# Gate and up tiles of a feed-forward layer taken through the k tiles together, alternating between two PSUM banks

## The chip, the cores and the metric

The kernel runs on one core of one Trainium2 chip. What counts is the device time of one execution in microseconds (us), the median of the runs shown. TensorE (PE) does the matmuls, and its weight loads stand apart as PEld; VectorE is DVE, ScalarE is ACT, GpSimd is POOL, SyncE is SP, which issues the DMA transfers.

## The reference: what is computed

Two transformer blocks, one after the other, on one sequence of 512 positions and 1024 channels, each two layers deep. A layer of the first block holds two feed-forward layers (before and after a mixing layer and a cross attention), a layer of the second block holds one: six feed-forward layers in all. Each is

```python
def swiglu(h, w_gate, w_up, w_down):
    return (jax.nn.silu(h @ w_gate) * (h @ w_up)) @ w_down
```

on the RMS-normed input, with 2816 hidden channels, and is added to the residual. Everything is float32.

## The kernel before, in words

**Layout and precision.** Activations lie transposed: 128 channels on the partitions, 512 positions along them. A weight matrix comes in tiles of 1024 x 128 (8 k tiles of 128 x 128). To hold float32 accuracy with the faster fp32r format, each operand is split into a rounded part and the rest: ACT rounds a weight tile (`w_hi`, L831, `round_weights`) and DVE subtracts (`w_lo`, L1149, `rest_of_weights`). A product takes three matmuls for each k tile, hi x hi (L419), hi x lo of the activation (L420) and lo x hi (L421), all into one PSUM bank: 24 matmuls of 128 x 512 for one weight tile. That is `chunk`.

**The ring.** There are four slots (`RING = 4`) of raw weights, of `w_hi` and `w_lo`, and of PSUM banks. Tile number n uses slot and bank n % 4. SP loads a raw tile when the tile four places earlier has been split; ACT rounds it as soon as the raw tile is there and PE is done with the tile before it in that slot (semaphore `tiles`, raised by the last matmul of a tile); DVE then writes `w_lo` and raises `split`. When DVE has read a bank, it raises `taken`. `chunk` waits for `split` of its own tile and for `taken` of its bank.

**A feed-forward layer** (`ffn` of each engine) goes in three groups of 8, 8 and 6 hidden tiles (`F_GROUPS`). For each hidden tile a gate tile and an up tile of weights follow each other in the ring (slots 0 and 1, then 2 and 3); then the group's part of the down projection runs as 8 chunks (`fn` k tiles each: 8, 8 or 6) over the hidden tiles `h_hi`, `h_lo`. The first two pairs of the first group (`first_two`, written out before the loop) stand apart; the loop over the others is L476 to L478.

**What DVE and ACT do for a pair.** After a gate tile: ACT rounds the slot's next weights (L831), DVE writes their rest (L1149), then takes the gate bank (L1206, `gate`), and ACT computes the tanh of it (L851). After an up tile: DVE takes the up bank (L1210), multiplies (L1213, which needs the tanh, and L1214); ACT rounds the up slot's next weights and the product (L854); DVE writes the rest of the up slot's weights (L1149) and then the rest of the product (`h_lo`, L1153), which raises `f_ready`. In code:

```python
def up(b4, j, f_at, h_at):
    v.wait_ge(tiles, 4 * b4 + j + 1)
    tt(up_t, bank[j][:, :], rstd[:, :], ALU.mult).then_inc(taken, 1)
    v.wait_ge(f_tanh, F_TILES * f + f_at + 1)
    chain.done(v, stt(gate_t, tanh_t, 1.0, gate_t, ALU.add, ALU.mult))
    tt(gate_t, gate_t, up_t, ALU.mult).then_inc(f_prod, 1)
    rest_of_weights(b4, j)
    v.wait_ge(f_rounded, F_TILES * f + f_at + 1)
    rest(tile(h_hi, h_at), tile(h_lo, h_at), gate_t, 1.0, f_ready)
```

The first down chunk of a group waits for `f_ready` of the group's last two hidden tiles, one just before each of its last two k tiles (L414, L415).

Of the kernel before, what the change touches and what calls it, by code (L numbers as in the profile page):

```python
# [32 lines left out]
P = 128  # L33
S = 512
D = 1024
F = 2816
KT = D // P
NQ = S // P
MEM = 256
RING = 4  # L40
# [113 lines left out]
def two_blocks(nc, A, out):  # L154
    ctx = ExitStack()
    with ctx:
        def sb(name, shape, dt=F32):
            return ctx.enter_context(nc.sbuf_tensor(name, shape, dt))

        def sem(name):  # L160
            return ctx.enter_context(nc.semaphore(name))
# [3 lines left out]
        w_hi, w_lo = sb("w_hi", [P, RING, CH], F32R), sb("w_lo", [P, RING, CH], F32R)  # L165
# [7 lines left out]
        with ExitStack() as operands:  # L173
            u_hi, u_lo, h_hi, h_lo = (
                operands.enter_context(nc.sbuf_tensor(n, [P, KT * S], F32R)) for n in ("u_hi", "u_lo", "h_hi", "h_lo"))
        spare = sb("spare", [P, 4 * KT * S])
        U_HI, U_LO, H_HI = 0, KT, 2 * KT
        bank = [ctx.enter_context(nc.psum_tensor(f"bank{i}", [P, S], F32)) for i in range(8)]
# [104 lines left out]
        split = sem("split")  # L283
        tiles = sem("tiles")
        taken = sem("taken")
# [115 lines left out]
        def _(pe):  # L401
            mm = nc.tensor.matmul

            def chunk(b4, j, rhs_hi, rhs_lo, kn=KT, last=None, n=S, ks=None):


                at = 4 * b4 + j
                ks = ks or range(kn)
                if ks[0] == 0:
                    pe.wait_ge(split, at + RING + 1)  # L410
                    pe.wait_ge(taken, at + 1)
                s = j % RING
                for k in ks:
                    if last is not None and k >= kn - 2:  # L414
                        pe.wait_ge(last[0], last[1] - (kn - 1 - k))  # L415
                    w = slice(k * P, (k + 1) * P)
                    r = slice(k * n, (k + 1) * n)
                    o = bank[s][:, 0:n]
                    mm(o, w_hi[:, s, w], rhs_hi[:, r], start=k == 0, stop=False)  # L419
                    mm(o, w_hi[:, s, w], rhs_lo[:, r], start=False, stop=False)  # L420
                    ins = mm(o, w_lo[:, s, w], rhs_hi[:, r], start=False, stop=k == kn - 1)  # L421
                if ks[-1] == kn - 1:
                    ins.then_inc(tiles, 1)

            def stat(q):

                pe.wait_ge(sq_sum, 8 * q)
                for t in range(NQ):
                    ins = mm(bank[7][:, t:t + 1], sumsq[:, t * P:(t + 1) * P], one, start=True, stop=True)
                if q == 8:  # L430
                    for t in range(NQ):
                        ins = mm(bank[7][:, NQ + t:NQ + t + 1], j_sum[:, t * P:(t + 1) * P], one, start=True, stop=True)
                ins.then_inc(stat_mm, 1)

            def spread(q):

                pe.wait_ge(stat_diag, q + 1)
                mm(bank[7][:, :], ones, diag, start=True, stop=True).then_inc(stat_bc, 1)

            def first_two(b4, q, j, **kw):  # L440

                last = (u_ready, 8 * q + 8)
                if j == 0:
                    pe.wait_ge(u_ready, 8 * q + 6)
                chunk(b4, j, u_hi, u_lo, last=last if j == 0 else None)
                if j == (1 if q == 8 else 0) and q:
                    stat(q)
                if j == 1 and q and q != 8:
                    spread(q)

            def result_transpose(k):

                pe.wait_ge(z_rounded, k + 1)
                if k >= 2:
                    pe.wait_ge(x_set, 16 + k - 1)
                for t in range(NQ):
                    ins = nc.tensor.transpose(bank[4 + k % 2][:, t * P:(t + 1) * P], z_in[:, k * S + t * P:k * S + (t + 1) * P], ident)
                ins.then_inc(x_tr, 1)

            def ffn(b4, q, f, end=False):  # L460
                for g, (f0, fn) in enumerate(F_GROUPS):
                    if g == 0:
                        if not q:
                            for k in range(KT):
                                pe.wait_ge(u_ready, k + 1)
                                chunk(b4, 0, u_hi, u_lo, ks=range(k, k + 1))
                        for j in range(0 if q else 1, 4):
                            first_two(b4, q, j)
                            if not q and j == 1:
                                pe.wait_ge(par_in_set, 16 * 15)  # L470
                                for t in range(3):
                                    ins = nc.tensor.transpose(bank[6][:, t * P:(t + 1) * P], par_in[:, t * P:(t + 1) * P], ident)
                                ins.then_inc(par_tr, 1)
                            if not q and j == 2:
                                spread(0)
                    with pe.Fori(1 if g == 0 else 0, fn // 2) as i:  # L476
                        for j in range(4):
                            chunk(b4 + i, j, u_hi, u_lo)  # L478
                    b4 = b4 + fn // 2
                    pe.wait_ge(f_ready, F_TILES * f + f0 + fn - 2)  # L480
                    if end and g == len(F_GROUPS) - 1:
                        for k in range(KT):
                            chunk(b4, k, h_hi, h_lo, kn=fn, last=(f_ready, F_TILES * f + (f0 + fn)) if k == 0 else None)
                            if k >= 2:
                                result_transpose(k - 2)
                        result_transpose(6)
                        result_transpose(7)
                        continue
                    with pe.Fori(0, 2) as i:
                        for j in range(4):  # L490
                            chunk(b4 + i, j, h_hi, h_lo, kn=fn,
                                  last=(f_ready, F_TILES * f + (f0 + fn)) if j == 0 else None)
                    b4 = b4 + 2
# [34 lines left out]
            for k in range(KT):  # L528
                if k >= 4:
                    pe.wait_ge(x_set, k - 3)  # L530
                for t in range(NQ):
                    ins = nc.tensor.transpose(bank[4 + k % 4][:, t * P:(t + 1) * P],
                                              x_in[:, t * D + k * P:t * D + (k + 1) * P], ident)
                ins.then_inc(x_tr, 1)

            for l in range(2):
                L = l * (N_L1 // 4)
                ffn(L, 4 * l, 2 * l)


                b4, q, r0 = L + O_MIX // 4, 4 * l + 1, ROPES * l
                N0 = 4 * b4
                for c in range(len(IN1)):
# [7 lines left out]
                    if p == 1:  # L551
                        pe.wait_ge(taken, N0 + 2 + RING)
                        for t in range(NQ):
                            ins = nc.tensor.transpose(bank[7][:, 4 * t:4 * t + 4], w_idx_t[0:4, t * P:(t + 1) * P],
                                                      const[0:4, C_ID:C_ID + 4])
# [34 lines left out]
                for i in range(32 + LAG + 2):  # L590
# [20 lines left out]
                    if i == 11:  # L611
                        pe.wait_ge(ln_sq, 2 * l + 2)
                        for t in range(NQ):
                            for c in range(2):
                                ins = mm(bank[2][:, t:t + 1], y_buf[c][:, t * P:(t + 1) * P], one, start=c == 0, stop=c == 1)
# [10 lines left out]
                b4, q = L + O_WQ // 4, 4 * l + 2  # L626
                for c in range(8):
# [4 lines left out]
                    if 2 <= c < 6:  # L632
                        r = c - 2
# [3 lines left out]
                        for k in range(2):  # L637
                            for t in range(2):
                                ins = nc.tensor.transpose(bank[S_BANK[r % 2]][:, (2 * k + t) * P:(2 * k + t + 1) * P],
                                                          mem_in[:, t * D + (2 * r + k) * P:t * D + (2 * r + k + 1) * P], ident)  # L640
# [4 lines left out]
                b4 = L + O_KV // 4 + 2  # L645
# [10 lines left out]
                for i in range(16 + LAG + 2):  # L656
                    if i < 16:
# [3 lines left out]
                        for c in range(2):  # L661
                            ins = mm(bank[S_BANK[i % 3]][:, 0:MEM], qx[:, (2 * h + c) * S + t * P:(2 * h + c) * S + (t + 1) * P],  # L662
                                     km[:, (2 * h + c) * MEM:(2 * h + c + 1) * MEM], start=c == 0, stop=c == 1)
# [7 lines left out]
                    if n >= 5 and n % 4 == 1:  # L671
                        h = n // 4 - 1
                        pe.wait_ge(t_set, s0 + 4 * h + 4)
                        for d in range(2):
                            if 2 * h + d >= 3:
                                pe.wait_ge(o_ready, PV1 * l + 4 + 2 * h + d - 2)
                            for j in range(2):
                                ins = mm(bank[(2 * h + d + 1) % 3][:, :], vm[:, j * D + (2 * h + d) * P:j * D + (2 * h + d + 1) * P],  # L678
                                         ptx[h % 2][:, j * S:(j + 1) * S], start=j == 0, stop=j == 1)
# [4 lines left out]
            for l in range(2):  # L684
# [86 lines left out]
                for i in range(16 + LAG + 2):  # L771
                    if i < 16:
# [3 lines left out]
                        for j in range(2):  # L776
                            rows = slice(64 * j, 64 * j + 64)
                            ins = mm(bank[D_BANK[i % 2][j]][:, 0:P * (t + 1)], dq_t[rows, h * S + t * P:h * S + (t + 1) * P],
                                     dk_t[rows, h * S:h * S + P * (t + 1)], start=True, stop=True)
# [7 lines left out]
                    if n >= 5 and n % 4 == 1:  # L787
# [4 lines left out]
                        for j in range(NQ):  # L792
                            ins = mm(bank[2][:, j * P:S], dv_t[:, j * S + h * P:j * S + (h + 1) * P],
                                     d_pt[h % 2][:, j * S + j * P:(j + 1) * S], start=j == 0, stop=j == NQ - 1)
# [8 lines left out]
                b4 = L + O2_OUT // 4  # L803
# [12 lines left out]
                ffn(L + O2_FFN // 4, 9 + 2 * l, 4 + l, end=l == 1)  # L816

            stat(12)


# [973 lines left out]
```

## Time and profile before

| | |
|---|---|
| three timed runs | 3859.05, 3860.78, 3864.07 us; median 3860.78 |
| span of the profiled execution | 3862.4 us; no other time is given for this execution, and its span lies between the timed runs |
| TensorE busy | 3745.0 us, 97% of the span |
| DVE, ACT, POOL busy | 54%, 32%, 15% of the span |
| granted TensorE clock | full in most of the 40 slices |
| DMA | 318.71 MB, mean 83 GB/s |

The busy share of an engine is an average over the whole program. Matmuls are pipelined, so the length of one (some 0.39 us) is more than the distance from its start to the start of the next (some 0.23 us); the distance is what a matmul costs. The idle time at the end of a row is that of the engine just before it, with what ended it.

### The profile page before, as it was taken

What the parts mean: (1) busy time and instruction counts of PE and PEld (TensorE: products, weight loads), DVE (VectorE), ACT (ScalarE), POOL (GpSimd) and SP (SyncE); (2) the same over time, 40 slices, a digit from 0 to 9 for tenths busy, and PEclk for the clock granted to TensorE, in tenths of its full rate; (3) what the DMA queues carried; (4) which work ended last, traced back from release to release, by engine and by line L of the source; (5) the groups of instructions that cost most, each with busy time, mean ns of one, the idle gap of its engine ahead of it and who ended that gap; (6) DMA issues with size and microseconds to landing.
All of it is one profiled execution on the core that took longest, in us unless ns stands there. A gap on an engine that the chain in (4) does not pass through costs nothing.

```text
span 3862.4 us, 45781 instructions
## 1 busy us (share of the span) xinstructions
PE 3745.0 (97%) x16046; PEld 2897.6 (75%) x16046; DVE 2075.7 (54%) x3062; ACT 1222.6 (32%) x1789; POOL 572.4 (15%) x404
## 2 busy tenths in 40 slices
PE   8999988999999999999899999999899999999998
PEld 6887664777888788766578788877578877767887
DVE  5445596546444644559755544454664454465444
ACT  4223244333222322224434222232432232242222
POOL 0001182202000200027320200040020011020002
PEclk9999998999999999999899999999899999989999
DMA  5332220232332333222123233332033333213332
GB/s 149 93 94 75 69 71 28 82 104 82 98 93 83 102 93 93 78 71 66 39 77 109 77 93 95 87 90 67 26 101 95 93 87 88 70 39 93 93 94 64
DMA packets 623314, 318.71 MB, mean 83 GB/s; under 512 B 22448, under 2 KB 621384, under 8 KB 623176
## 3 DMA queue, kind: packets, MB, share of 16 engines
q1 hardware_dynamic: 623176, 316.89, 28.5%
q8 instruction: 84, 1.38, 0.1%
q14 instruction: 54, 0.44, 0.0%
HBM read 314.75 MB, written 2.10 MB: 82 GB/s over the span
## 4 chain that ended last, share of the span: by engine, by line
PE 86%; DVE 9%; ACT 2%; issue 2%; POOL 1%; DMA 0%; POOLq 0%; DVEq 0%; ACTq 0%; SPq 0%
PE bank L419 26%; PE bank L421 26%; PE bank L420 26%; DVE w_lo L1149 1%; DVE mem L1339 1%; PE bank L586 1%; DVE small L1338 1%; PE bank L513 1%; PE bank L596 1%; PE bank L678 1%; DVE mem L1331 1%; DVE spare L1629 1%; DVE mem L1158 1%; PE bank L662 1%; PE bank L567 1%
## 5 line engine op out<-in xcount | busy, mean ns | idle before, releaser
L831 ACT ACTIVATE w_hi<-raw 128x1024 fp32r<-128x1024 f32 x608 | 644.5, 1060 | 1930.5 <-PE bank L421 1929.3
L419 PE MATMUL bank<-u_hi,w_hi 128*128 128x512 f32 x3072 | 1243.6, 405 | 3.7 <-DVE u_lo L1153 2.0
L421 PE MATMUL bank<-u_hi,w_lo 128*128 128x512 f32 x3072 | 1220.5, 397 | 0.0
L420 PE MATMUL bank<-u_lo,w_hi 128*128 128x512 f32 x3072 | 1213.6, 395 | 0.0
L1149 DVE TENSOR_TENSOR w_lo<-raw,w_hi 128x1024 fp32r<-128x1024 f32 x608 | 812.3, 1336 | 725.2 <-ACT w_hi L831 724.6
L419 PEld LDWEIGHTS bank<-u_hi,w_hi 128*128 128x128 f32 x3072 | 580.2, 189 | 167.0 <-issue 24.0
L420 PEld LDWEIGHTS bank<-u_lo,w_hi 128*128 128x128 f32 x3072 | 580.2, 189 | 146.7 <-issue 9.0
L421 PEld LDWEIGHTS bank<-u_hi,w_lo 128*128 128x128 f32 x3072 | 579.4, 189 | 142.6
L419 PE MATMUL bank<-h_hi,w_hi 128*128 128x512 f32 (+1 forms) x1696 | 647.0, 381 | 2.1 <-DVE h_lo L1153 2.1
L421 PE MATMUL bank<-h_hi,w_lo 128*128 128x512 f32 (+1 forms) x1696 | 642.7, 379 | 0.0
L420 PE MATMUL bank<-h_lo,w_hi 128*128 128x512 f32 (+1 forms) x1696 | 639.9, 377 | 0.0
L419 PEld LDWEIGHTS bank<-h_hi,w_hi 128*128 128x128 f32 x1696 | 318.9, 188 | 69.3 <-DVE h_lo L1153 4.7
L421 PEld LDWEIGHTS bank<-h_hi,w_lo 128*128 128x128 f32 x1696 | 319.1, 188 | 66.7
L420 PEld LDWEIGHTS bank<-h_lo,w_hi 128*128 128x128 f32 x1696 | 319.0, 188 | 66.7 <-issue 1.0
L1678 POOL MEMSET mem<- 128x512 f32 x12 | 6.3, 527 | 2408.1 <-DVE x L1192 2408.1
L1192 DVE SCALAR_TENSOR_TENSOR x<-bank,x 128x512 f32 (+1 forms) x192 | 132.4, 690 | 408.4 <-PE bank L421 408.3
L1210 DVE TENSOR_TENSOR mem<-bank,rstd 128x512 f32<-128x512 f32 x132 | 91.2, 691 | 332.7 <-PE bank L421 332.7
L1739 POOL TENSOR_TENSOR mem<-mem,spare 128x512 f32<-128x512 f32 x120 | 176.1, 1498 | 99.2 <-ACT spare L959 98.7
L1675 POOL TENSOR_TENSOR mem<-mem 128x512 f32<-128x512 f32 x96 | 181.2, 1888 | 7.5
L1153 DVE SCALAR_TENSOR_TENSOR u_lo<-x,par,u_hi (+1 forms) x96 | 151.5, 1578 | 10.2 <-ACT u_hi L835 10.0
L851 ACT ACTIVATE mem<-mem 128x512 f32<-128x512 f32 x126 | 79.7, 633 | 238.3 <-DVE mem L1206 238.3
L1674 POOL TENSOR_TENSOR mem<-x 128x512 f32 x96 | 123.8, 1290 | 111.5 <-DVE x L1192 99.4
(198 smaller groups left out, 2405.3 us busy)
## 6 DMA issues: line engine op xcount, KB each, us to landing
raw<-in_w_in SPq DMA_DIRECT2D x92, 512.0 KB, 3.7
raw<-in_ffn_w_gate SPq DMA_DIRECT2D x88, 512.0 KB, 3.8
raw<-in_ffn_w_up SPq DMA_DIRECT2D x88, 512.0 KB, 3.8
raw<-in_ffn_w_down SPq DMA_DIRECT2D x64, 512.0 KB, 3.9
raw<-in_w_gate SPq DMA_DIRECT2D x44, 512.0 KB, 3.8
raw<-in_w_up SPq DMA_DIRECT2D x44, 512.0 KB, 3.8
raw<-in_w_out SPq DMA_DIRECT2D x32, 512.0 KB, 3.9
raw<-in_xa_wkv SPq DMA_DIRECT2D x32, 512.0 KB, 3.9
```

What stands on the lines that cost most here:

```text
L419: mm(o, w_hi[:, s, w], rhs_hi[:, r], start=k == 0, stop=False)
L420: mm(o, w_hi[:, s, w], rhs_lo[:, r], start=False, stop=False)
L421: ins = mm(o, w_lo[:, s, w], rhs_hi[:, r], start=False, stop=k == kn - 1)
L831: a(w_hi[:, j, :], raw[:, j, :], ACT.Copy).then_inc(rounded, 1)
L851: a(tanh_t, gate_t, ACT.Tanh, scale=0.5).then_inc(f_tanh, 1)
L1149: tt(w_lo[:, j, :], raw[:, j, :], f32(w_hi[:, j, :]), ALU.subtract).then_inc(split, 1)
L1153: stt(dst_lo, src, scale, f32(dst_hi), ALU.mult, ALU.subtract).then_inc(e, 1)
L1192: stt(tile(x, k), bank[j][:, :], factor, tile(x, k), ALU.mult, ALU.add).then_inc(taken, 1)
L1210: tt(up_t, bank[j][:, :], rstd[:, :], ALU.mult).then_inc(taken, 1)
L1674: chain.done(pool, tt(square, tile(x, k), tile(x, k), ALU.mult))
L1675: tt(sumsq, sumsq, square, ALU.add).then_inc(sq_sum, 1)
L1739: tt(conv[n % 2], conv[n % 2], tap_t[n % 4], ALU.add).then_inc(tap_added, 1)
```

## The change: what it does

A new function `chunk_pair` takes the place of two calls of `chunk`, in the loop over the gate and up tiles only. It waits for `split` and `taken` of the second tile of the pair (the counts include the first), and goes through the k tiles once, with each of the three kinds of matmul done for the gate bank and then for the up bank. The last matmul of either bank raises `tiles`. The pairs before the loop, the down projection, all other layers, and every other engine's program stay as they are.

```diff
+            def chunk_pair(b4, j, rhs_hi, rhs_lo, kn=KT):
+
+                at = 4 * b4 + j
+                pe.wait_ge(split, at + 1 + RING + 1)
+                pe.wait_ge(taken, at + 1 + 1)
+                slots = (j % RING, (j + 1) % RING)
+                for k in range(kn):
+                    w = slice(k * P, (k + 1) * P)
+                    r = slice(k * S, (k + 1) * S)
+                    for s in slots:
+                        mm(bank[s][:, :], w_hi[:, s, w], rhs_hi[:, r], start=k == 0, stop=False)
+                    for s in slots:
+                        mm(bank[s][:, :], w_hi[:, s, w], rhs_lo[:, r], start=False, stop=False)
+                    for s in slots:
+                        ins = mm(bank[s][:, :], w_lo[:, s, w], rhs_hi[:, r], start=False, stop=k == kn - 1)
+                        if k == kn - 1:
+                            ins.then_inc(tiles, 1)
...
                     with pe.Fori(1 if g == 0 else 0, fn // 2) as i:
-                        for j in range(4):
-                            chunk(b4 + i, j, u_hi, u_lo)
+                        for j in (0, 2):
+                            chunk_pair(b4 + i, j, u_hi, u_lo)
```

PE at the end of the loop's body and the start of the down projection, before: bank3 holds the up tile of the body's second pair, bank2 (its gate tile) was finished 24 matmuls earlier.

```order
L419 MATMUL bank3<-u_hi,w_hi 128x512
L420 MATMUL bank3<-u_lo,w_hi 128x512
L421 MATMUL bank3<-u_hi,w_lo 128x512
L476 REGISTER_ALU
L476 COMPARE_AND_BRANCH
L489 UNCONDITIONAL_BRANCH [waits f_ready]
L489 ISA
L411 REGISTER_ALU [waits split]
L419 MATMUL bank0<-h_hi,w_hi 128x512 [waits taken]
```

The same place with the change (the new lines L435, L437 and L439 stand for L419 to L421):

```order
L435 MATMUL bank2<-u_hi,w_hi 128x512
L435 MATMUL bank3<-u_hi,w_hi 128x512
L437 MATMUL bank2<-u_lo,w_hi 128x512
L437 MATMUL bank3<-u_lo,w_hi 128x512
L439 MATMUL bank2<-u_hi,w_lo 128x512
L439 MATMUL bank3<-u_hi,w_lo 128x512
L494 REGISTER_ALU
L494 COMPARE_AND_BRANCH
L507 UNCONDITIONAL_BRANCH [waits f_ready]
L507 ISA
L411 REGISTER_ALU [waits split]
L419 MATMUL bank0<-h_hi,w_hi 128x512 [waits taken]
```

The gate tile's last matmul now stands one place before the up tile's last, not 24 places; the number of matmuls is the same.

PE at the start of the loop's body, where it is entered from the chunks written out before it, before:

```order
L421 MATMUL bank3<-u_hi,w_lo 128x512
L476 UNCONDITIONAL_BRANCH
L476 ISA
L411 REGISTER_ALU [waits split]
L419 MATMUL bank0<-u_hi,w_hi 128x512 [waits taken]
L420 MATMUL bank0<-u_lo,w_hi 128x512
L421 MATMUL bank0<-u_hi,w_lo 128x512
```

and with the change, where the waits for `split` and `taken` are for the second tile of the pair:

```order
L421 MATMUL bank3<-u_hi,w_lo 128x512
L494 UNCONDITIONAL_BRANCH
L494 ISA
L429 REGISTER_ALU [waits split]
L435 MATMUL bank0<-u_hi,w_hi 128x512 [waits taken]
L435 MATMUL bank1<-u_hi,w_hi 128x512
L437 MATMUL bank0<-u_lo,w_hi 128x512
```

The up tile's first matmul moved from the place after the gate tile's 24th to the one after its first, and its waits with it.

## Rows read from the trace of the kernel before

**Rows 1.** The page: busy time and instructions of TensorE; shares of the ending chain.

```profile
PE 3745.0 (97%) x16046; PEld 2897.6 (75%) x16046; DVE 2075.7 (54%) x3062; ACT 1222.6 (32%) x1789; POOL 572.4 (15%) x404
...
PE 86%; DVE 9%; ACT 2%; issue 2%; POOL 1%; DMA 0%; POOLq 0%; DVEq 0%; ACTq 0%; SPq 0%
```

**Rows 2.** Groups by line and form: matmul and weight load (count, busy, mean, idle before).

```profile
L420 PE MATMUL bank<-u_lo,w_hi 128*128 128x512 f32 x3072 | 1213.6, 395 | 0.0
...
L420 PEld LDWEIGHTS bank<-u_lo,w_hi 128*128 128x128 f32 x3072 | 580.2, 189 | 146.7 <-issue 9.0
```

**Rows 3.** Timeline at an up tile's end (start, length, instruction, idle before).

```profile
100.07 0.40 PE L421 MATMUL bank<-u_hi,w_lo 128*128 128x512 f32 x1
...
100.31 0.40 PE L419 MATMUL bank<-u_hi,w_hi 128*128 128x512 f32 x1
...
100.51 0.69 DVE L1210 TENSOR_TENSOR mem<-bank,rstd 128x512 f32<-128x512 f32 x1 [2.68 <-PE bank L421]
100.54 0.39 PE L420 MATMUL bank<-u_lo,w_hi 128*128 128x512 f32 x1
```

**Rows 4.** Timeline of TensorE in a stretch at half the granted clock.

```profile
468.74 0.63 PE L421 MATMUL bank<-u_hi,w_lo 128*128 128x512 f32 x1
469.17 0.63 PE L419 MATMUL bank<-u_hi,w_hi 128*128 128x512 f32 x1
```

**Rows 5.** Timeline at the end of a group of six feed-forward tiles.

```profile
357.67 0.39 PE L421 MATMUL bank<-u_hi,w_lo 128*128 128x512 f32 x1
...
358.10 1.06 ACT L831 ACTIVATE w_hi<-raw 128x1024 fp32r<-128x1024 f32 x1 [2.02 <-PE bank L421]
...
361.17 0.40 PE L421 MATMUL bank<-h_hi,w_lo 128*128 128x512 f32 x1
361.17 0.68 DVE L1153 SCALAR_TENSOR_TENSOR h_lo<-mem,h_hi 128x512 f32 x1
...
361.91 0.50 PE L419 MATMUL bank<-h_hi,w_hi 128*128 128x512 f32 x1 [0.34 <-DVE h_lo L1153]
```

**Rows 6.** Timelines of ACT and DVE: rounding a gate tile's weights, then the rest.

```profile
106.10 1.06 ACT L831 ACTIVATE w_hi<-raw 128x1024 fp32r<-128x1024 f32 x1 [2.82 <-PE bank L421]
...
107.20 1.22 DVE L1149 TENSOR_TENSOR w_lo<-raw,w_hi 128x1024 fp32r<-128x1024 f32 x1 [2.94 <-ACT w_hi L831]
```

**Rows 7.** Timeline of DVE, first feed-forward: both tiles of the pair finished.

```profile
47.91 1.22 DVE L1149 TENSOR_TENSOR w_lo<-raw,w_hi 128x1024 fp32r<-128x1024 f32 x1
...
49.65 0.68 DVE L1210 TENSOR_TENSOR mem<-bank,rstd 128x512 f32<-128x512 f32 x1
...
51.77 1.22 DVE L1149 TENSOR_TENSOR w_lo<-raw,w_hi 128x1024 fp32r<-128x1024 f32 x1
52.90 0.69 DVE L1153 SCALAR_TENSOR_TENSOR h_lo<-mem,h_hi 128x512 fp32r<-128x512 f32 x1
```

**Rows 8.** Timeline at the start of the first feed-forward's gate and up loop.

```profile
42.99 0.40 PE L421 MATMUL bank<-u_hi,w_lo 128*128 128x512 f32 x1
...
44.20 0.50 PE L419 MATMUL bank<-u_hi,w_hi 128*128 128x512 f32 x1 [0.81 <-DVE mem L1206]
...
46.18 1.22 DVE L1149 TENSOR_TENSOR w_lo<-raw,w_hi 128x1024 fp32r<-128x1024 f32 x1
```

**Rows 9.** Timelines of TensorE at three idle times (idle in the square brackets).

```profile
407.13 1.07 PE L509 MATMUL bank<-mem,const 64*64 64x512 f32 x2 [1.55 <-DVE mem L1158]
...
550.73 2.08 PE L509 MATMUL bank<-mem,const 128*128 128x512 f32 x2 [3.19 <-DVE mem L1158]
...
2564.25 1.87 PE L429 MATMUL bank<-const,mem 128*128 128x1 f32 x8 [3.10 <-POOL mem L1675]
```

**Rows 10.** Stretches after idle times: us, busy PE, PEld, DVE, ACT, POOL, PEclk, DMA, GB/s.

```profile
550.80:556.80 6.00, 6.00 (x12) 4.07 (x13) 5.83 (x10) 0.34 (x1) 3.91 (x4) 0.50 0.32 87
...
2564.60:2570.60 6.00, 6.00 (x23) 5.42 (x23) 0.67 (x4) 0.00 (x0) 1.81 (x2) 0.50 0.00 0
...
408.00:414.00 6.00, 6.00 (x26) 4.50 (x26) 2.08 (x3) 0.00 (x0) 1.67 (x1) 1.00 0.33 87
```

## The prediction, made before the run

> **What bounds the kernel now.** I read the page first: TensorE is busy for 3745.0 us of a span of 3862.4, and 86% of the chain that ended last is TensorE's [rows 1]. So the time changes only by what a matmul costs and by how long TensorE stands. Next the groups by line: L419, L420 and L421 have 3072 matmuls each on the activations `u`, and each matmul has a weight load of its own (3072 loads of 189 ns beside 3072 matmuls), with no idle time before the matmuls of L420 [rows 2]. Then the timeline, for the distance from start to start. In the down projection 15 matmuls lie between the starts at 357.67 and 361.17 [rows 5]: 3.50 / 15 = 0.2333 us each, and 0.70 us for the three of a k tile. All 5760 matmuls that change place cost this: a layer's loops hold 3 + 4 + 3 = 10 passes with two pairs of 48 matmuls each, and there are six layers. The question is whether alternation makes them cheaper, and what TensorE then waits for where each loop begins and ends.
>
> **The pace of the matmuls.** The kernel before changes its bank after every tile. At 100.07 an up tile ends (DVE takes its bank at 100.51), and the next tile's first matmul, into another bank, starts at 100.31, or 0.24 later; that matmul overwrites its bank where all later ones add to it, and its successor follows 0.23 later [rows 3]. If adding twice running to one bank cost time, the first distance would be shorter than 0.2333, and if the adding did, the second would be. Neither is, to the 0.01 us of the rows. Counts of matmuls, loads and columns stay the same. So I put alternation at nothing. The bounds: at half the granted clock, 1.2 GHz, the starts are 0.43 apart [rows 4]; half of that, 0.215, is what a matmul would cost if all that comes on top at 2.4 GHz went away, a gain of 5760 x (0.2333 - 0.215) = 105 us; at the other end the 0.24 of the bank change for every matmul costs 5760 x 0.0067 = 39 us. Both distances are one reading of 0.01 us from 0.2333, so I stay there.
>
> A further way in which order could matter: L419 and L420 of one tile use the same weights, stand next to each other before, and no longer do. The rows show no use made of it: L420 has a full load of 189 ns for every matmul, like the others [rows 2], and it follows L419 at the common pace [rows 3]. The Trainium skill (TensorE: Matmul & The Clock Gate, section "Step-by-step: what each phase is for") says that loading is apart from computing so that weights can be loaded once for repeated matmuls. By that rule the change would give up every such reuse; by the rows there is none to give up, and the sum holds nothing for it.
>
> **The end of each group: the main term.** Before, the gate tile is finished a whole tile (5.6 us) before the up tile, so the rounding of its slot's next weights, their rest, the taking of its bank and the tanh lie beside the up tile's matmuls. Now both end together, and DVE and ACT do all of it after the last matmul, in their old order. Let T be the start of the up tile's last matmul. The gate tile's last starts at T - 0.23. ACT starts rounding 0.43 after the start of a tile's last matmul (357.67 to 358.10 [rows 5]), so at T + 0.20; it takes 1.06, and DVE begins the rest of those weights 0.04 after that (106.10 + 1.06 to 107.20 [rows 6]), at T + 1.30. From there DVE has already done the whole sequence once with both tiles finished and no idle time of note: it begins the gate slot's weights at 47.91, takes the up bank at 49.65, begins the up slot's weights at 51.77, and ends `h_lo` at 52.90 + 0.69 = 53.59 [rows 7], 5.68 us in all. So `h_lo` ends at T + 6.98, and TensorE goes on 0.06 later (361.85 to 361.91 [rows 5]): T + 7.04. Before, that was 361.91 - 357.67 = T + 4.24.
>
> TensorE wants this tile for the last k tile of the first down chunk. With 8 k tiles that is at T + 0.23 + 7 x 0.70 = 5.13, with 6 at T + 0.23 + 5 x 0.70 = 3.73.
> - Groups of 8 (two in each of six layers, 12): before no wait, since 4.24 is under 5.13; now 7.04 - 5.13 = 1.91, and 0.11 for the slower first matmul after a wait (0.50 against 0.39 [rows 5]): 2.02. 12 x 2.02 = 24.2 us.
> - Groups of 6 (one in each layer, 6): before 4.24 - 3.73 = 0.51, now 3.31: 2.80 more. 6 x 2.80 = 16.8 us.
>
> All later work follows TensorE, so these waits are given back nowhere. The last group of the last layer has its own code, but the same waits.
>
> **The start of the first layer's loop.** There DVE is late with the setup. TensorE ends a tile with the matmul at 42.99 and goes on at 44.20, when the gate bank is free. The pair also needs the up tile's weights, whose rest DVE begins at 46.18 and ends at 47.40 [rows 8]; with 0.06, TensorE goes on at 47.46: 3.26 us more, once.
>
> **Inside the loops** I cost the new waits at nothing. The up slot's weights are ready at T + 1.30 + (51.77 + 1.22 - 47.91) = T + 6.38 [rows 7], and the pair that uses them starts when the other pair's 48 matmuls are through, at T + 48 x 0.2333 = T + 11.2: 4.8 us of cover, and were that gone, every us beyond it would count some 100 times. The banks are taken earlier still. SP's loads wait for the same `split`; a raw tile is wanted when the following pair of that slot ends, over 15 us later.
>
> **The clock.** Where TensorE stood for 3.19 us in a dense stretch, the granted clock was 0.50 for the following 6.00 us, and the same after 3.10 us; after 1.55 us it stayed at 1.00 [rows 9, 10]. (The 3.19 occurs twice; both times the clock fell.) The groups of 6 now stand for 7.04 - (0.23 + 14 x 0.2333 + 0.39) = 3.15 us, the first loop for 47.46 - 43.39 = 4.07: seven places. The groups of 8 stand for 1.75, near the 1.55: no fall. Some 6.2 us at half the clock do 3.1 us of work less: 7 x 3.1 = 21.7 us. Bounds: none falls, 0; the twelve fall too, 37 more.
>
> **Sum.** 24.2 + 16.8 + 3.3 + 21.7 = 66.0 us. The span of the profiled execution is 3862.4, which gives 3928.4; it is 1.6 over the median of the runs shown, so 3926.8 on that scale, say **3927**. A change of 0.2%, some 8 us, is about what a measurement of this kernel can tell from none.
>
> **The rivals.**
> - *The waits come, the clock does not fall* (or in a few of the places): 3927 - 22 = 3905. For it: the new waits are a little shorter than 3.19, and the rows have only three such cases, each followed by sparser work than a down chunk. Against: all three fell. 20%.
> - *The clock falls in the twelve groups of 8 as well:* 3927 + 37 = 3964. For it: 1.75 is beyond the 1.55 that did not do it. 10%.
> - *Faster: alternation takes away what a second addition to one bank costs,* at the 5760 matmuls. At the full 105 us the time is 3927 - 105 = 3822; it decides the sign once a matmul becomes cheaper by 66 / 5760 = 0.0115 us, that is below 0.222. For it: 0.2333 is more than half of 0.43, and the rows don't say what the surplus is. Against: the bank change in [rows 3] has the same distance. 6%; with a gain just about the loss, no change, another 3%.
> - *Cycling through the banks disturbs the stream and the clock falls inside the loops.* All 5760 matmuls at 0.43 would cost 5760 x 0.197 = 1130 us, and one loop in twenty 57 us: 3984 or more. Against: the bank change of [rows 3] shows no gap, and the loops run at full clock. 2%. The Trainium skill (same page, section "A second HAM failure mode: psum-queue depth-cycling") tells of a kernel that cycled through banks and lost throughput in this way; the trace before, which cycles through four, does not show it.
>
> **How the numbers follow.** The forecast (waits and some seven falls) has 59%. The range 3896 to 3964 takes in the case without falls less 9 us (the pace a reading's fraction better, or shorter waits) and the case with twelve more; some 15% lies outside, most of it below. Faster by over 0.2%: 6%, same 3%, slower 91%.
>
> **What would show it.** In the profile after: the distance between L435, L437 and L439 starts still 0.233 on average; a wait of TensorE for DVE `h_lo` before the last k tile of each group's first down chunk, idle some 1.75 us in 12 places and 3.15 in 6 (before, 0.34 in the groups of 6 alone [rows 5]); one wait of 4.07 for the first loop's weights; half-clock stretches after the long ones. A distance under 0.222, or no such waits, would make the prediction wrong.

## The result, and the profile after

| | before | with the change |
|---|---|---|
| median of the timed runs | 3861.01 us (3859.05 to 3864.07, 4 runs) | 3915.73 us (3910.10 to 3922.85, 4 runs) |
| span of the profiled execution | 3862.4 us | 3908.5 us |
| TensorE busy | 3745.0 us | 3752.6 us |
| TensorE idle for DVE `h_lo` | 2.1 us, 6 times | 39.5 us, 18 times |

The change makes the kernel slower: ratio 1.0137, 95% interval 1.0125 to 1.0149. That is 54.7 us, and by the interval 48 to 58. The forecast was 3927, with a range of 3896 to 3964.

The page of the kernel after, engines and the chain that ended last (by engine, then by line), to be held against [rows 1]:

```profile
PE 3752.6 (96%) x16046; PEld 2898.5 (74%) x16046; DVE 2077.1 (53%) x3062; ACT 1209.4 (31%) x1789; POOL 572.1 (15%) x404
...
PE 83%; DVE 10%; ACT 3%; issue 2%; POOL 1%; DMA 0%; DVEq 0%; POOLq 0%; ACTq 0%; SPq 0%
PE bank L419 14%; PE bank L421 13%; PE bank L420 13%; PE bank L437 11%; PE bank L435 11%; PE bank L439 11%; DVE w_lo L1167 2%; DVE mem L1357 1%; PE bank L604 1%; DVE small L1356 1%; PE bank L531 1%; ACT w_hi L849 1%; PE bank L614 1%; PE ban
```

TensorE's share of the chain went from 86% to 83%; its busy time did not fall. The new lines L435, L437 and L439 carry what L419 to L421 carried in the loops. Their groups by line and form, with the matmuls of the down projection:

```profile
L437 PE MATMUL bank<-u_lo,w_hi 128*128 128x512 f32 x1920 | 604.6, 396 | 0.0
L435 PE MATMUL bank<-u_hi,w_hi 128*128 128x512 f32 x1920 | 603.5, 395 | 2.6 <-DVE w_lo L1167 2.6
L439 PE MATMUL bank<-u_hi,w_lo 128*128 128x512 f32 x1920 | 603.3, 395 | 0.0
L419 PE MATMUL bank<-h_hi,w_hi 128*128 128x512 f32 x1440 | 577.8, 401 | 39.5 <-DVE h_lo L1171 39.5
```

A matmul of the new order has the same mean length, 395 to 396 ns, as one of the old (395 for L420 [rows 2]), and the three lines have one wait between them. The distance is the same too. These two rows of the timeline each hold the last two matmuls of a group's last pair (gate, then up), the second group of 8 and the group of 6 that follows it:

```profile
252.42 0.62 PE L439 MATMUL bank<-u_hi,w_lo 128*128 128x512 f32 x2
```

```profile
366.41 0.62 PE L439 MATMUL bank<-u_hi,w_lo 128*128 128x512 f32 x2
```

They are 113.99 us apart. Between them lie 8 down chunks of 24 matmuls and 6 pairs of 48, which is 480 matmuls, and one wait of the first kind shown below. In the kernel before, the same 480 matmuls lie between the last one of the second group's last up tile and that of the group of 6, at 357.67 [rows 5]:

```profile
245.67 0.40 PE L421 MATMUL bank<-u_hi,w_lo 128*128 128x512 f32 x1
```

That is 112.00 us without a wait, or 0.2333 each. The 1.99 us more are the wait's: 2.13 - 0.23 from start to start, and some 0.1 for the slower first matmul after it (0.50 against 0.39 long). So alternation gave nothing and took nothing; what changed is what TensorE waits for. Its waits by what they were for (total us, times, longest):

```profile
PE bank L419 <- DVE h_lo L1171: 39.5, 18, 3.1
...
PE bank L435 <- DVE w_lo L1167: 2.6, 1, 2.6
```

The 39.5 us are 12 idle times of 1.73 to 1.74 after groups of 8 and 6 of 3.13 after groups of 6 (20.8 and 18.8). One of each in TensorE's timeline, first after a group of 8:

```profile
121.15 0.39 PE L421 MATMUL bank<-h_hi,w_lo 128*128 128x512 f32 x1
123.28 0.50 PE L419 MATMUL bank<-h_hi,w_hi 128*128 128x512 f32 x1 [1.74 <-DVE h_lo L1171]
```

and after the group of 6, with the DVE instructions that end the wait:

```profile
370.14 0.40 PE L421 MATMUL bank<-h_hi,w_lo 128*128 128x512 f32 x1
...
371.79 1.22 DVE L1167 TENSOR_TENSOR w_lo<-raw,w_hi 128x1024 fp32r<-128x1024 f32 x1
...
372.93 0.68 DVE L1171 SCALAR_TENSOR_TENSOR h_lo<-mem,h_hi 128x512 f32 x1
...
373.67 0.80 PE L419 MATMUL bank<-h_hi,w_hi 128*128 128x512 f32 x1 [3.13 <-DVE h_lo L1171]
...
374.26 0.63 PE L420 MATMUL bank<-h_lo,w_hi 128*128 128x512 f32 x1
```

From start to start it is 123.28 - 121.15 = 2.13 and 373.67 - 370.14 = 3.53 us, where 0.23 is the common distance. Before, the groups of 8 had no such wait and those of 6 had one of 0.34 us idle [rows 5]. The chain that ended last, in order of time, runs through the place that the change opened (start, length, what):

```profile
366.57 0.24 PE bank L439
...
366.84 1.07 ACT w_hi L849
...
367.93 0.05 DVE w_lo L1167
...
369.07 0.70 DVE mem L1224
...
369.79 0.64 ACT mem L869
...
370.46 0.70 DVE mem L1231
```

It leaves TensorE at the gate tile's last matmul, and goes through ACT's rounding of the gate slot's next weights, the rest of them on DVE, the gate bank, the tanh and the product: the work that lay beside the up tile's matmuls before.

### The profile page after: what moved, and what is told of

Its sections match the earlier page's. It is cut to its first block, busy times and chain, and to the rows that moved or that the text cites. A ratio compares the mean times of both kernels' runs of the same rounds, so it can differ in the third digit from the quotient of the medians.

```text
span 3908.5 us, 45541 instructions
## 1 busy us (share of the span) xinstructions
PE 3752.6 (96%) x16046; PEld 2898.5 (74%) x16046; DVE 2077.1 (53%) x3062; ACT 1209.4 (31%) x1789; POOL 572.1 (15%) x404
## 4 chain that ended last, share of the span: by engine, by line
PE 83%; DVE 10%; ACT 3%; issue 2%; POOL 1%; DMA 0%; DVEq 0%; POOLq 0%; ACTq 0%; SPq 0%
PE bank L419 14%; PE bank L421 13%; PE bank L420 13%; PE bank L437 11%; PE bank L435 11%; PE bank L439 11%; DVE w_lo L1167 2%; DVE mem L1357 1%; PE bank L604 1%; DVE small L1356 1%; PE bank L531 1%; ACT w_hi L849 1%; PE bank L614 1%; PE bank L696 1%; DVE h_lo L1171 1%
## 5 line engine op out<-in xcount | busy, mean ns | idle before, releaser
L419 PE MATMUL bank<-h_hi,w_hi 128*128 128x512 f32 (+1 forms) x1696 | 651.0, 384 | 39.5 <-DVE h_lo L1171 39.5
L421 PE MATMUL bank<-h_hi,w_lo 128*128 128x512 f32 (+1 forms) x1696 | 644.2, 380 | 0.0
L420 PE MATMUL bank<-h_lo,w_hi 128*128 128x512 f32 (+1 forms) x1696 | 641.7, 378 | 0.0
L435 PE MATMUL bank<-u_hi,w_hi 128*128 128x512 f32 x1920 | 603.5, 395 | 2.6 <-DVE w_lo L1167 2.6
L437 PE MATMUL bank<-u_lo,w_hi 128*128 128x512 f32 x1920 | 604.6, 396 | 0.0
L439 PE MATMUL bank<-u_hi,w_lo 128*128 128x512 f32 x1920 | 603.3, 395 | 0.0
L419 PE MATMUL bank<-u_hi,w_hi 128*128 128x512 f32 x1152 | 483.0, 419 | 2.9 <-DVE u_lo L1171 2.0
L421 PE MATMUL bank<-u_hi,w_lo 128*128 128x512 f32 x1152 | 459.1, 398 | 0.0
L420 PE MATMUL bank<-u_lo,w_hi 128*128 128x512 f32 x1152 | 458.7, 398 | 0.0
L435 PEld LDWEIGHTS bank<-u_hi,w_hi 128*128 128x128 f32 x1920 | 360.9, 188 | 90.4 <-issue 3.0
L439 PEld LDWEIGHTS bank<-u_hi,w_lo 128*128 128x128 f32 x1920 | 360.7, 188 | 88.8
L437 PEld LDWEIGHTS bank<-u_lo,w_hi 128*128 128x128 f32 x1920 | 360.7, 188 | 87.0
L419 PEld LDWEIGHTS bank<-h_hi,w_hi 128*128 128x128 f32 x1696 | 320.3, 189 | 112.1 <-DVE h_lo L1171 47.4
L421 PEld LDWEIGHTS bank<-h_hi,w_lo 128*128 128x128 f32 x1696 | 320.2, 189 | 67.3
L420 PEld LDWEIGHTS bank<-h_lo,w_hi 128*128 128x128 f32 x1696 | 320.7, 189 | 66.5 <-issue 1.0
L419 PEld LDWEIGHTS bank<-u_hi,w_hi 128*128 128x128 f32 x1152 | 219.5, 191 | 81.7 <-issue 24.2
L420 PEld LDWEIGHTS bank<-u_lo,w_hi 128*128 128x128 f32 x1152 | 219.5, 191 | 57.2 <-issue 9.0
L421 PEld LDWEIGHTS bank<-u_hi,w_lo 128*128 128x128 f32 x1152 | 218.8, 190 | 53.9
```

What stands on the lines that cost most here:

```text
L435: mm(bank[s][:, :], w_hi[:, s, w], rhs_hi[:, r], start=k == 0, stop=False)
L437: mm(bank[s][:, :], w_hi[:, s, w], rhs_lo[:, r], start=False, stop=False)
L439: ins = mm(bank[s][:, :], w_lo[:, s, w], rhs_hi[:, r], start=False, stop=k == kn - 1)
```

## The experiments

Each was timed beside the kernel before on the same chip; ratios are to it, with a 95% interval. There the kernel before took 3864.26 us (median of 29 runs, beside the first four experiments) and 3865.5 (23 runs, beside the last four), where it took 3861.01 above: so an experiment is to be judged by its ratio, and a forecast in us by its ratio to 3861. Edits are against the change, except where the kernel before is named; `...` stands for lines left out. Theory A is that the time goes where the last pair of a group is finished on DVE and ACT with both tiles done at once; theory B, the rival, that alternating between two banks costs time at every pair.

### Alternation kept, the last pair of each group apart

```diff
-                    with pe.Fori(1 if g == 0 else 0, fn // 2) as i:
+                    apart = 1
+                    with pe.Fori(1 if g == 0 else 0, fn // 2 - apart) as i:
                         for j in (0, 2):
                             chunk_pair(b4 + i, j, u_hi, u_lo)
+                    if apart:
+                        chunk_pair(b4 + fn // 2 - 1, 0, u_hi, u_lo)
+                        for j in (2, 3):
+                            chunk(b4 + fn // 2 - 1, j, u_hi, u_lo)
```

> Edit: only the last pair of each group goes back to one tile after the other; 102 of the 120 pairs still alternate. Theory A (the time is lost where DVE and ACT finish the last pair of a group with both tiles done at once, 18 places): those 18 waits go back to what they were before, and what is left is the longer wait at the first loop, 3.3 us and a clock fall there of some 1.7: 3861 + 5 = 3866 us, with alternating matmuls at 0.2333 us. Theory B (alternation itself costs time in each pair, 55 us over 120 pairs): 102 / 120 of it stays, 3861 + 47 = 3908 us.

Measured: 3866.97 us, ratio 1.0012 (1.0002 to 1.0022). Theory A gave 3866 (1.0013), theory B 3908 (1.0122). 102 of 120 pairs alternate, and the loss is gone but for some 5 us. Where that lies, the timeline of this kernel shows, at the first layer's loop:

```profile
44.25 0.40 PE L421 MATMUL bank<-u_hi,w_lo 128*128 128x512 f32 x1
48.80 1.22 PE L435 MATMUL bank<-u_hi,w_hi 128*128 128x512 f32 x2 [4.15 <-DVE w_lo L1172]
```

TensorE stands for 4.15 us there, for the up tile's weights, where the kernel before stood for 0.81 [rows 8]. The first matmuls after it are slow; the granted clock is 0.50 in this stretch, in the columns of [rows 10]:

```profile
47.70:54.40 6.70, 5.60 (x13) 4.45 (x14) 6.57 (x9) 3.65 (x5) 0.00 (x0) 0.50 0.60 171
```

### The same, and the first layer's first pass apart

```diff
-                    with pe.Fori(1 if g == 0 else 0, fn // 2) as i:
+                    start = 1 if g == 0 else 0
+                    if g == 0 and not q:
+                        for j in range(4):
+                            chunk(b4 + 1, j, u_hi, u_lo)
+                        start = 2
+                    with pe.Fori(start, fn // 2 - 1) as i:
...
```

> Edit: as the run with the last pair apart, and in the first layer the first pass of the first loop also goes one tile after the other; 100 of 120 pairs alternate. Theory A: nothing of the loss is left, 3861 us, within 0.2% of the kernel before, and TensorE waits at that place as long as before (0.8 us idle). Theory B: 100 / 120 of 55 us, 3861 + 46 = 3907 us.

Measured: 3861.02 us, ratio 1.0001 (0.9992 to 1.0010). Nothing of the loss is left, with 100 of 120 pairs alternating. TensorE's waits for `h_lo` are those of the kernel before:

```profile
PE bank L419 <- DVE h_lo L1179: 2.1, 6, 0.3
```

So the first loop's wait was the rest, and theory B, which gave 3907 (1.0119), has fallen.

### No alternation, but both tiles ending together

The edit is against the kernel before.

```diff
...
+                for t, s in enumerate(slots):
+                    at = 4 * b4 + j + t
+                    pe.wait_ge(split, at + RING + 1)
+                    pe.wait_ge(taken, at + 1)
+                    for k in range(kn):
...
+                        mm(bank[s][:, :], w_hi[:, s, w], rhs_hi[:, r], start=k == 0, stop=False)
+                        mm(bank[s][:, :], w_hi[:, s, w], rhs_lo[:, r], start=False, stop=False)
+                        if k < kn - 1:
+                            mm(bank[s][:, :], w_lo[:, s, w], rhs_hi[:, r], start=False, stop=False)
+                for s in slots:
+                    mm(bank[s][:, :], w_lo[:, s, w], rhs_hi[:, r], start=False, stop=True).then_inc(tiles, 1)
```

> Edit: no alternation. Each pair runs its gate tile and then its up tile, with the waits of each, but the gate tile's last matmul is held back to stand just before the up tile's last. Theory A: the waits at the ends of the groups are those of the change, 2.1 us after each group of 8 and 3.5 us after each group of 6 from start to start, 41 us in all, and some five clock falls of 1.7 us; no longer wait at the first loop: 3861 + 49 = 3910 us. Theory B: without alternation the time is that of the kernel before, 3861 us.

Measured: 3914.49 us, ratio 1.0135 (1.0119 to 1.0152), against 1.0137 for the change. Its waits:

```profile
PE bank L419 <- DVE h_lo L1170: 39.5, 18, 3.1
```

The same 39.5 us in the same number of places, 18, without alternation. The granted clock fell after four of the six long waits. With the change, the kernel before and the two runs above, all four combinations are there: what loses the time is that both tiles end together, and only in a group's last pair.

### The change, with the product ahead of the weights on DVE and ACT

In the loops DVE takes both banks, makes the product and `h_lo`, and only then the rest of the two slots' weights; ACT does the tanh before the gate slot's rounding and the product's rounding before the up slot's.

```diff
...
                         for jj in range(2):
-                            rest_of_weights(b4 + i, 2 * jj)
                             gate(b4 + i, 2 * jj, i * 2 + (f0 + jj))
-                            up(b4 + i, 2 * jj + 1, i * 2 + (f0 + jj), i * 2 + jj)
+                            up(b4 + i, 2 * jj + 1, i * 2 + (f0 + jj), i * 2 + jj, weights=False)
+                            rest_of_weights(b4 + i, 2 * jj)
+                            rest_of_weights(b4 + i, 2 * jj + 1)
```

> Edit: the change with another order on DVE and ACT in the loops: the banks, the tanh and the product come first, the next weights of both slots after it. Theory A: h_lo of the last pair then ends 4.5 us after the start of the up tile's last matmul, not 7.0, so the groups of 8 wait for nothing and the groups of 6 some 0.3 us more than before; with the first loop's 5 us that is 3861 + 7 = 3868 us. Theory B: all 120 pairs alternate, so the loss of 55 us stays, 3916 us.

Measured: 3871.99 us, ratio 1.0023 (1.0015 to 1.0032); theory A gave 3868 against 3861, or 1.0018. All 120 pairs alternate and all end together, and most of the loss is gone, because the queue behind the last matmul is shorter. DVE's timeline at the same group of 6, whose last matmul starts at 364.06 here:

```profile
364.26 0.69 DVE L1233 TENSOR_TENSOR mem<-bank,rstd 128x512 f32<-128x512 f32 x1 [4.51 <-PE bank L439]
...
366.37 0.69 DVE L1241 TENSOR_TENSOR mem<-mem 128x512 f32<-128x512 f32 x1
368.01 0.69 DVE L1180 SCALAR_TENSOR_TENSOR h_lo<-mem,h_hi 128x512 f32 x1 [0.95 <-ACT h_hi L880]
368.62 2.35 DVE L1176 TENSOR_TENSOR w_lo<-raw,w_hi 128x1024 fp32r<-128x1024 f32 x2
```

`h_lo` ends at 368.70, 4.64 after that start, where the change has 373.61 - 366.64 = 6.97. The expectation said 4.5. TensorE's wait is left in the groups of 6 alone:

```profile
PE bank L419 <- DVE h_lo L1180: 4.8, 6, 0.8
```

What remains, some 9 us by the ratio, is mostly the first loop: TensorE stands for 4.1 us there, and half clock follows as in the first run.

### The two kinds of group apart

First the groups of 6, then the groups of 8, have their last pair one tile after the other; the rest is the change.

```diff
+                    apart = int(fn == 6)
-                    with pe.Fori(1 if g == 0 else 0, fn // 2) as i:
+                    with pe.Fori(1 if g == 0 else 0, fn // 2 - apart) as i:
...
+                    if apart:
+                        chunk_pair(b4 + fn // 2 - 1, 0, u_hi, u_lo)
+                        for j in (2, 3):
+                            chunk(b4 + fn // 2 - 1, j, u_hi, u_lo)
```

Groups of 6 apart:

> Edit: the last pair of the groups of 6 goes one tile after the other again; the groups of 8 stay as in the change. Theory A with the clock (waits of 3.5 us from start to start make the granted clock fall, those of 2.1 don't): 12 x 2.0 = 24 us and the first loop's 5, 29 us over the kernel before, a ratio of 1.0075, with no half-clock stretch after the groups of 8. Were the falls as likely there, 12 x 1.7 = 20 us more, 1.0127.

Measured: 3890.75 us, ratio 1.0073 (1.0058 to 1.0087), on the forecast of 1.0075. After the groups of 8 the granted clock stays full. The waits (12 of 1.73 to 1.74 us, and 0.34 after the groups of 6 as before), and one such stretch, in the columns of [rows 10]:

```profile
PE bank L419 <- DVE h_lo L1176: 22.8, 18, 1.7
...
124.90:128.30 3.40, 3.40 (x15) 2.76 (x16) 1.92 (x2) 1.06 (x1) 0.00 (x0) 1.00 0.57 154
```

Groups of 8 apart (the same edit with `fn == 8`):

> Edit: the last pair of the groups of 8 goes one tile after the other again; the groups of 6 stay as in the change. Theory A with the clock: 6 x 2.8 = 17 us, five or six falls of 3.4 us at half clock, that is 1.7 us each or 9 us, and the first loop's 5: 31 us over the kernel before, 1.0080. If the falls cost nothing: 22 us, 1.0057.

Measured: 3892.01 us, ratio 1.0082 (1.0068 to 1.0096), on the 1.0080 with clock falls; the 1.0057 without them lies outside the interval. The clock fell after four of the six waits. The waits, and stretches after the first two, both after an idle time of 3.13 us:

```profile
PE bank L419 <- DVE h_lo L1176: 18.8, 6, 3.1
...
370.40:373.80 3.40, 3.40 (x15) 2.77 (x16) 2.02 (x3) 1.79 (x2) 1.16 (x2) 1.00 0.41 120
1267.00:1270.00 3.00, 2.99 (x7) 2.41 (x8) 0.91 (x2) 1.30 (x2) 0.43 (x1) 0.50 0.44 131
```

### Work put into the wait

The first two down chunks of each group run up to their last k tile, and then both last k tiles; once on the kernel before, once on the change (in the last layer's own code too, which is left out here).

```diff
...
-                    with pe.Fori(0, 2) as i:
+                    ready = (f_ready, F_TILES * f + (f0 + fn))
+                    for ks in (range(fn - 1), range(fn - 1, fn)):
+                        for j in range(2):
+                            chunk(b4, j, h_hi, h_lo, kn=fn, last=ready if j == 0 else None, ks=ks)
+                    for j in (2, 3):
+                        chunk(b4, j, h_hi, h_lo, kn=fn)
+                    with pe.Fori(1, 2) as i:
                         for j in range(4):
-                            chunk(b4 + i, j, h_hi, h_lo, kn=fn,
-                                  last=(f_ready, F_TILES * f + (f0 + fn)) if j == 0 else None)
+                            chunk(b4 + i, j, h_hi, h_lo, kn=fn)
```

On the kernel before:

> Edit: the kernel before, with the first two down chunks of each group run up to their last k tile, and only then both last k tiles. The second chunk's matmuls cover the wait for the last hidden tile. Theory A: the wait after the groups of 6 (0.51 us and a slower first matmul, 0.61) goes, 6 x 0.6 = 3.7 us, a ratio of 0.9990. Rival: that wait was paid nowhere else either, or the two tiles ending together cost as much later, 1.0000.

Measured: 3855.52 us, ratio 0.9987 (0.9978 to 0.9997). The interval just leaves out 1, with the forecast 0.9990 inside it. No wait for `h_lo` is left. But after a group of 6 the first chunk now ends 15 matmuls (3.5 us) later, and where the next layer's sums of squares wait for it TensorE stands longer once: 6.5 us at the longest, where it was 3.10 [rows 9]:

```profile
PE bank L429 <- POOL mem L1684: 7.3, 2, 6.5
```

Those 3.4 us take back nearly all of the 3.7 that the six waits gave. The forecast left that out, so its match is not for its reason alone, and that this version is faster at all is not shown by its trace.

On the change:

> Edit: the change, with the first two down chunks of each group run up to their last k tile, and only then both last k tiles. Theory A: the work put in the wait's place covers it (13 k tiles of 0.70 us from the end of a group of 6 give 7.2 us, the product is ready at 7.0), so all 18 waits go, with those of the kernel before: 5 us for the first loop less 3.7, a ratio of 1.0003. Theory B (alternation itself costs): 1.0135 stays.

Measured: 3866.02 us, ratio 1.0010 (1.0000 to 1.0020). All 18 waits are covered, all 120 pairs alternate, and the kernel is back within some 4 us of the one before; the forecast 1.0003 lies inside the interval, 1.0135 far outside. The longer wait for the sums of squares is there too (6.6 us at the longest), and the forecast lacked it here as well. Groups by line of this kernel:

```profile
L435 PE MATMUL bank<-u_hi,w_hi 128*128 128x512 f32 x1920 | 602.0, 394 | 4.1 <-DVE w_lo L1176 4.1
L419 PE MATMUL bank<-h_hi,w_hi 128*128 128x512 f32 x1440 | 570.9, 396 | 0.0
```

## Why the prediction was right, step by step

- **The pace of the matmuls:** right. 0.2333 us before and after, and no difference between 100 alternating pairs and none. The bound of 105 us to be gained was not there, nor the 39 to be lost. The rival that alternation makes a matmul cheaper has fallen, and so has the one that cycling through the banks makes the clock fall inside the loops: L435, L437 and L439 have one wait in 5760 matmuls.
- **The wait after a group:** right in place, cause and size. The start of the last k tile was put at T + 7.04; measured 373.67 - 366.64 = T + 7.03. A wait of 1.91 in the groups of 8 was forecast, 1.90 measured (2.13 less 0.23); 3.31 in the groups of 6, 3.30 measured. The two terms, 24.2 and 16.8, came to 12 x 2.00 = 24.0 and 6 x 2.80 = 16.8. That DVE's old order of work could be read off one pair of the kernel before [rows 7] is what made this exact.
- **The first loop:** right in place. The forecast had TensorE go on at 47.46, and in the profile after it goes on at 47.64:

```profile
44.62 0.40 PE L421 MATMUL bank<-u_hi,w_lo 128*128 128x512 f32 x1
47.64 0.73 PE L435 MATMUL bank<-u_hi,w_hi 128*128 128x512 f32 x2 [2.62 <-DVE w_lo L1167]
```

 The idle time is 2.62, not the 4.07 of the forecast, since in this execution TensorE came to the place 1.63 later, after a fall of the clock in the first chunk (0.50 from 25.00 to 28.30) that the profile before does not have; with the last pairs apart it was 4.15.
- **Inside the loops:** nothing was forecast, nothing is there.
- **The clock:** the step that failed in size. "7 x 3.1 = 21.7 us" took the 6 us at half clock that followed the long idle times before [rows 10]. In the profile after, the clock came back after 3.4 us:

```profile
373.10:376.50 3.40, 2.83 (x7) 2.26 (x8) 1.26 (x3) 1.14 (x2) 0.27 (x1) 0.50 0.39 116
...
3211.30:3214.70 3.40, 3.39 (x15) 2.75 (x16) 1.98 (x3) 1.79 (x2) 1.14 (x2) 1.00 0.45 118
...
123.30:126.70 3.40, 3.40 (x15) 2.76 (x16) 1.92 (x2) 1.06 (x1) 0.00 (x0) 1.00 0.52 154
```

 The first stretch is at half clock, as are those after three of the other long waits and the last one; at 3211.30 it is not, after the same 3.13 us. From the start at 373.67, nine matmuls took 3.48 us, where 9 x 0.2333 = 2.10: a loss of 1.38, of which 0.10 is the slower first matmul. Five such falls cost 1.3 to 1.6 us each, some 7, and the first loop's 1.5. So the term was 9, not 22. After the groups of 8 (123.30) it stayed full, as forecast. The number of falls was nearly right, six of the seven places; their length was not. The trace of the kernel before had a shorter fall too, which the prediction did not use: a wait of 2.58 us, soon after it 0.50 for 3.30 us with TensorE busy throughout, and full clock again:

```profile
831.42 0.44 PE L513 MATMUL bank<-const,mem 128*128 128x128 f32 x2 [2.58 <-DVE mem L1513]
...
833.40:836.70 3.30, 3.30 (x9) 2.65 (x8) 1.27 (x4) 1.13 (x4) 0.00 (x0) 0.50 0.35 104
836.90:840.00 3.10, 3.10 (x19) 2.65 (x18) 2.52 (x9) 2.24 (x8) 0.00 (x0) 1.00 0.00 0
```

 Half of 3.3 us, seven times, would have made the term some 12 and the forecast some 56 us.
- **The sum** with the measured terms is 24.0 + 16.8 + 3.4 + 9 = 53 us; the medians differ by 54.7. The forecast of 66 was high by its clock term. The measured 3915.73 lies about midway between the forecast (3927) and the rival without falls (3905), so the time alone does not choose between them; the rows above do: the clock fell, and each fall cost half of what was put down. The spans of the two profiled executions differ by 46.1 only. Part of the difference lies away from the change: from the end of the first layer's last wait to the end of the second feed-forward's first group

```profile
373.67:1013.84 640.17, 608.53 (x2634) 452.83 (x2635) 408.51 (x653) 232.51 (x395) 191.67 (x134) 0.96 0.26 74
```

 it is 640.17 us here (with one fall after the wait in it), and in the kernel before it is 643.73 to the same place, at a granted clock of 0.95 where it is 0.96 here:

```profile
361.91:1005.64 643.73, 613.34 (x2635) 455.87 (x2635) 410.11 (x655) 234.75 (x397) 191.42 (x134) 0.95 0.26 74
```

 The clock falls at other places in each execution; the four timed runs of the change lie within 12.8 us.

## What to carry to other kernels

When two tiles that were finished one after the other are interleaved, ask first what the other engines did for the first one under cover of the second: all of that moves behind the last matmul. Here it cost nothing while another pair followed (11.2 us of matmuls), and at the end of every group, where the next stage needs the result at once, it cost what the matmuls still left to TensorE did not cover: 2.0 us after 5.13 us of cover, 2.8 more than before after 3.73. Changing the accumulator bank for each matmul is no gain where the rows show that a change of bank is followed by the same distance as none; and where a wait of this kind can't be shortened, the next chunk's matmuls can be put into it, if nothing waits for the chunk that ends later by it; here one place did, for 3.4 us more.

## What the runs showed of the hardware that was not expected

The same idle time did not always make the clock fall. TensorE stood for 3.13 us in the six groups of 6 of a run, between the same instructions; the granted clock fell to 0.50 after five of them in the change, after four in the kernel with the groups of 8 apart and after four in the one without alternation, and not after the rest. After 1.73 to 1.74 us it fell in none of the 12 places of any of the three kernels that have them. Idle time alone does not decide: in the kernel before it fell after 2.58 us (831.42 above).

How long half clock lasted varied too. Twelve of those thirteen falls lasted 3.4 us; one, in the kernel without alternation, was longer, after the same 3.13 us and with the same dense matmuls behind it. There the clock was 0.50 for the 5.87 us that followed the wait:

```profile
2552.73 0.79 PE L419 MATMUL bank<-h_hi,w_hi 128*128 128x512 f32 x1 [3.13 <-DVE h_lo L1170]
...
2558.79 0.39 PE L421 MATMUL bank<-h_hi,w_lo 128*128 128x512 f32 x1
...
2552.73:2558.60 5.87, 5.87 (x14) 4.61 (x15) 2.58 (x3) 2.39 (x3) 2.57 (x3) 0.50 0.34 91
```

Here 14 matmuls took 6.06 us, where 14 x 0.2333 = 3.27: a loss of 2.79, about twice that of the others. After the first loop's 4.15 us in the run with the last pairs apart half clock lasted 6.8 us, with dense matmuls following as well. So the some 6 us of [rows 10] can occur in dense work; in the places of the change they did not. What decides between fall and no fall, and how long it lasts, was not tried.
